# Ten expert groups in place of eleven, with the token rows of seven of them picked by a product

**Trace summary.** How to read it: one execution, slowest core, us unless ns; L and a number is a source line. 1 busy time by engine, 2 the same in 40 slices (tenths; PEclk the granted TensorE clock), 3 DMA queues, 4 the chain that set the end, 5 groups by cost and what they waited for, 6 DMA issues and landing times.

```text
span 911.4 us, 11774 instructions
## 1 busy us (share of the span) xinstructions
PE 872.4 (96%) x4813; PEld 545.3 (60%) x4813; DVE 361.2 (40%) x822; ACT 180.6 (20%) x368; POOL 93.1 (10%) x91
## 2 busy tenths in 40 slices
PE   6999899999999999899999999999989999899994
PEld 3446756766677774488868888877455333333331
DVE  5735846532133337555184533633264111101014
ACT  4126612100000000321224224440111111001001
POOL 0034242310110110300000000000200000000000
PEclk9999999999999999999999999999989999999998
DMA  9997776643334447023433222023968999999993
GB/s 365 427 419 280 289 312 260 249 160 128 127 148 176 185 184 277 0 93 104 173 129 148 93 94 93 9 93 129 429 273 314 364 413 423 418 421 423 418 416 122
DMA packets 24652, 218.29 MB, mean 239 GB/s; under 512 B 3657, under 2 KB 3937, under 8 KB 10002
## 3 DMA queue, kind: packets, MB, share of 16 engines
q1 hardware_dynamic: 21330, 205.76, 56.6%
q0 software_dynamic: 3264, 11.72, 3.5%
HBM read 218.65 MB, written 2.10 MB: 242 GB/s over the span
## 4 chain that ended last, share of the span: by engine, by line
PE 84%; DVE 5%; DMA 4%; SPq 3%; ACT 2%; issue 2%; DVEq 0%; ACTq 0%
PE psum L2435 12%; PE psum L2457 9%; PE psum L517 8%; PE psum L1459 7%; PE psum L471 6%; PE psum L2223 6%; DMA scr<-in_gates 4%; PE psum L1514 3%; PE psum L800 3%; PE psum L2416 3%; PE psum L2195 3%; PE psum L1483 3%; PE psum L2167 2%; PE psum L594 2%; SPq L2075 1%
## 5 line engine op out<-in xcount | busy, mean ns | idle before, releaser
L2435 PE MATMUL psum<-hT,ring 128*128 128x256 f32 x512 | 115.4, 379 | 1.1 <-issue 1.1
L2435 PEld LDWEIGHTS psum<-hT,ring 128*128 128x128 f32 x512 | 97.1, 190 | 26.7 <-issue 14.2
L517 PE MATMUL psum<-hT,ring 128*128 128x272 f32 x320 | 74.2, 393 | 0.0
L517 PEld LDWEIGHTS psum<-hT,ring 128*128 128x128 f32 x320 | 60.6, 190 | 12.9 <-issue 0.5
L2457 PE MATMUL psum<-scr 128*128 128x512 f32 x128 | 59.5, 592 | 0.0
L2896 DVE TENSOR_TENSOR scr<-ring 128x512 f32<-128x512 f32 x16 | 11.1, 692 | 121.6 <-PE psum L2457 121.6
L471 PE MATMUL psum<-hT,ring 128*128 128x256 f32 x256 | 58.6, 383 | 0.0
L2223 PE MATMUL psum<-ring,hT 128*128 128x512 f32 (+1 forms) x128 | 55.3, 596 | 2.2 <-ACT hT L2528 2.2
L1459 PE MATMUL psum<-ring,hT 128*32 128x512 f32 (+1 forms) x240 | 56.7, 594 | 0.6 <-DMA scr<-in_gates 0.6
L1459 PE MATMUL psum<-scr,hT 128*64 128x512 f32 (+1 forms) x192 | 51.8, 615 | 2.4 <-issue 2.4
L1868 DVE TENSOR_TENSOR scr<-psum,scr 128x256 f32<-128x256 f32 x11 | 4.7, 425 | 120.5 <-ACT scr L1628 120.5
(11 more groups left out here) (575 smaller groups left out, 1270.4 us busy)
## 6 DMA issues: line engine op xcount, KB each, us to landing
ring<-in_stream SPq DMA_DIRECT2D x54, 2048.0 KB, 9.0
ring<-in_gates SPq DMA_DIRECT2D x9, 2048.0 KB, 22.2
ring<-in_downs SPq DMA_DIRECT2D x14, 1024.0 KB, 21.3
scr<-in_gates SPq DMA_DIRECT2D x6, 2048.0 KB, 26.2
scr<-in_gates SPq DMA_DIRECT2D x8, 1024.0 KB, 23.9
scr<-in_downs SPq DMA_DIRECT2D x8, 1024.0 KB, 16.0
scr<-in_stream SPq DMA_DIRECT2D x3, 2048.0 KB, 18.9
rowB<-in_rows POOLq DMA_DIRECT2D x5, 1024.0 KB, 11.8
```

Source lines behind the costliest of these rows:

```text
L517: last = mm(psum[:, g % 4, 0:L2], w[:, k, m * P:(m + 1) * P], hT[:, k, :], start=(k == 0), stop=(k == KD - 1))
L2435: last = mm(psum[:, f if f < 4 else 0, 0:NT], w[:, k, m * P:(m + 1) * P], hT[:, k, META:L2], start=(k == 0), stop=(k == KD - 1))
```

**Old kernel.**

| | before |
|---|---|
| median of 3 (lowest to highest) | 910.9 us (907.94 to 912.36) |
| the profiled execution's own time | 913.34 us |
| its span | 911.4 us |
| PE busy, share of the span | 872.4 us, 96% |
| DVE, ACT, POOL busy | 40%, 20%, 10% |
| bytes read from HBM | 218.65 MB, 242 GB/s over the span |
| expert stage, 740 to 880 us: DMA share | 1.00 to 1.02, 415 to 425 GB/s |

**Task.**

```python
logits, weights = router(h)                       # 256 tokens, 1024 wide
for e in range(32):                               # gate, up: 1024 x 256, down: 256 x 1024, float32
    hid = silu(t @ w_gate[e]) * (t @ w_up[e])
    y += (hid * combine[:, e, None]) @ w_down[e]
out = layer_norm(ALPHA * h + y)
```

**Patch.**

`BIG` goes from 6 to 2: three pairs of ranked experts become one, five groups of four become six, and eleven groups become ten. From group 3 on (`PICKED`), a group's rows are no longer fetched by indirect DMA: VectorE writes a one-hot of places (`picks`), and TensorE multiplies the token rows by it, two token tiles for each of the eight column blocks. Indices are only made for groups 1 and 2. The order of the first six groups' sizes (pair, pair, pair, four, pair, four) is as before.

```diff
-BIG = 6
+BIG = 2
-PLACE_OF = (0, 1, 2, 3, 8, 4, 9, 5, 10, 6, 7)
+PLACE_OF = (0, 1, 2, 3, 9, 4, 5, 6, 7, 8)
...
+        PICKED = 3
+        picked = arena(1824, T, P)
...
-        LATE = 6
+        LATE = NP - 5
...
             def gather(p):
+                if p >= PICKED:
+                    pe.wait_ge(S.pick, p - PICKED + 1)
+                    pe.wait_ge(S.yv, 2 * (p - 1))
+                    for k in range(KD):
+                        for t in range(T):
+                            last = mm(psum[:, k // 4, (k % 4) * P:(k % 4 + 1) * P], X[:, t, k * P:(k + 1) * P],
+                                      picked[:, t, :], start=(t == 0), stop=(t == T - 1))
+                    last.then_inc(S.xg, 1)
+                    return
...
+            def picks(p):
+                shift = past[:, 12:16]
+                dve.wait_ge(S.xg, p)
+                step(v.tensor_scalar(shift, place, -float(P * PLACE_OF[p]), None, ALU.add))
+                for t in range(T):
+                    last = v.tensor_scalar(picked[:, t, :], C("iota", 0, P), shift[:, 2 * t:2 * t + 1], None, ALU.is_equal)
+                step(last)
+                for t in range(T):
+                    last = v.scalar_tensor_tensor(picked[:, t, :], C("iota", 0, P), shift[:, 2 * t + 1:2 * t + 2],
+                                                  picked[:, t, :], ALU.is_equal, ALU.add)
+                last.then_inc(S.pick, 1)
...
                 if p + 1 < NP:
                     scatter_rows(p + 1)
+                if PICKED <= p + 2 < NP:
+                    picks(p + 2)
...
-            for p in range(1, NP):
-                if p == FIXED // 2:
-                    pool.wait_ge(S.idx, 6)
+            for p in range(1, PICKED):
                 gather_rows(p)
```

More of the change, by code:

```diff
@@ L203, in build @@
             gram ab rd_mm rd_v rd_a u_mm uv landed8 s_mm sv vn_mm vn_v o_mm o_v os orv on on_tr
-            mod_ev flag sel xg xgv sct yv yh idx hrow xr0 landed9 perm entries
+            mod_ev flag sel xg xgv sct yv yh idx hrow xr0 landed9 perm entries pick
             """.split()
@@ L1806, in full_entries @@
                 step(v.tensor_scalar(low, ranks, BIG - 0.5, None, ALU.is_lt))
-                v.tensor_scalar(code[:, FIXED:NE], ranks, 32.0, 193.0, ALU.mult, ALU.add)
-                step(v.tensor_scalar(rise, ranks, 32.0, 832.0, ALU.mult, ALU.add))
+                v.tensor_scalar(code[:, FIXED:NE], ranks, 32.0, 1.0 + 64 * FIXED - 32 * BIG, ALU.mult, ALU.add)
+                step(v.tensor_scalar(rise, ranks, 32.0, 32.0 * RANKED, ALU.mult, ALU.add))
                 v.tensor_copy(code[:, 0:FIXED], C("code", 0, FIXED))
@@ L1828, in full_entries, with indices @@
                 assert steps[0] == ENTRY_STEPS
[L1830 to L1840, removed]
+            def indices():
+                early = slice(1, PICKED)
+                v.tensor_copy(table[:, early], psum[:, 3, early]).then_inc(S.idx, 1)
+                dve.wait_ge(S.idx, 1)
+                v.tensor_scalar(past[:, early], table[:, early], 0.5, 8192.0, ALU.is_lt, ALU.mult).then_inc(S.idx, 1)
+                dve.wait_ge(S.idx, 2)
+                v.scalar_tensor_tensor(gidx[:, early], table[:, early], -1.0, past[:, early], ALU.add, ALU.add)\
                     .then_inc(S.idx, 1)
@@ L1849, in dve_gathered @@
             dve.wait_ge(S.lg_mm, 4)
-            indices(1, 3)
+            indices()
             choice_weights()
@@ L1877, in dve_gathered @@
                     dve.wait_ge(S.lg_mm, 5)
-                    indices(3, 11)
+                    v.tensor_copy(table[:, 0:22], psum[:, 4, 0:22]).then_inc(S.idx, 1)
+                    dve.wait_ge(S.idx, 4)
                     scatter_rows(0)
```

**After the run.** New time over old: 1.0071, so slower.

The changed kernel takes 918.29 us (median of six runs, 913.85 to 920.86) against 910.2 us (six runs, 906.53 to 912.5) for the kernel before: a ratio of 1.0071, 95% interval 1.0041 to 1.0100. It is slower, by 0.7% by this ratio and by 8.1 us (0.9%) by the medians, outside the stated range of 902 to 914 us.

The account below looks back on a forecast made before the run. The prediction took the full DMA streaming expert weights to bound the kernel: 3.8 us saved on row gathers, 1 us added for idle DMA, about -2.8 us in sum, giving 908.0 us, range 902.0 to 914.0.

Parts of the forecast that it names:

- The DMA sets the end, TensorE only waits for weights late in the stream, later delays are covered by weights in flight: Expert stage after 690 us: DMA full from 720 us at 414 GB/s; the chain waits 32.01 us for the last weights.
- A gather by products costs 2.7 us more: Each of seven gathers on TensorE: estimated 3.7 us at full clock, where 8 transposes took 1.02 us.
- One group fewer buys little: TensorE saves about 7.0 us of gate and up, 3.4 scatter, 3.6 down, but only waited for weights late in the stream.
- 1.6 MB of rows leave the DMA, 3.8 us: Software DMA queue: eight of ten row gathers go, some 1.6 MB, saving 3.8 us at 414 GB/s.
- Late slots leave the DMA idle at 735 to 743 us, 1 to 3 us: Group three's gather delays slot release by 2.7 us with little queued; 1 to 3 us of idle DMA, not made up.
- The way to slower that I named: Gathers take 5.8 us, slots come 4.8 us late, DMA idles 8 us against 3.8 saved: 915 us; slower overall: 0.16.
- The dense path: Runs if over two ranked experts exceed 32 tokens: far over 1000 us, one chance in twenty.

**Why the prediction was wrong.**

The main cause of the measured outcome: in the expert stage TensorE had next to no idle time left, and the change makes its work longer on balance. Seven gathers by products add 19.3 us, 18 keep-warm products (their result is never used, they only keep TensorE's clock up) add 7.95 us ahead of group six, and one group fewer takes off 15.4 us. The 18 products tip it: with these alone taken out the changed kernel took 909.64 us instead of 918.29 us, where the kernel before, beside it, took 911.22 us. Taking out the seven gathers in their place, with all rows fetched by indirect DMA, brought it to 912.52 us.

- **"The DMA sets the end, TensorE only waits for weights late in the stream, later delays are covered by weights in flight": the step that failed.** I read it from the DMA's full share (1.00 to 1.02) and from 32.01 us of a weight's landing in the chain, and so TensorE's added work got no term in the sum. The DMA was full, but TensorE was too: between the start of the second group's gate and up and the end of the last one's, 187 us, it waited at most 3.0 us for weights. The 32.01 us are no such wait. They count from the issue; the transfer is 1 MB, some 2.5 us by itself at the 418 GB/s that were moved at 850 to 890 us (an estimate), and the DMA was full with other weights meanwhile. TensorE waited 0.6 us for it. So nearly all that is added to TensorE beyond 3.0 us comes out at the end: the eleven groups of before with gathers by products took 929.48 us, 18.3 us more for 22.0 us added. The Trainium skill, "Perfetto Trace Analysis", section "Optimization Strategy", says to look for the gaps between an engine's slices in the stretch in question and for what they wait on. Done for TensorE on the trace of before, this gives the 3.0 us, too little to cover seven gathers.
- **What was not in the sum: the keep-warm products.** The diff's line `LATE = NP - 5` was passed over. `LATE` decides when the scatter moves behind the down product, and also from which group on keep-warm products stand between the gates. With ten groups it became 5, group six became a group of four, and 48 records became 66. No weight was awaited there: with the 18 taken out, the next gate and up began at once, and the stretch up to the last gate and up was 7.9 us shorter.
- **"A gather by products costs 2.7 us more": right.** It took 3.77 us against 1.02 us, 2.75 each, 19.3 us for seven; I had estimated 3.7 us. The Trainium skill, "Perfetto Trace Analysis", section "Transposes", asks for the transpose operation instead of a standard matmul where something is to be transposed. Here a gathered group's 8 transposes took 1.02 us and the products, which also select the rows and save their fetch, 3.77 us; no run makes the same transpose by a standard matmul. That these 2.7 us would be covered by weights in flight failed with the first step.
- **"One group fewer buys little": wrong in the same way.** It takes some 15.4 us out of TensorE's chain, and it pays for most of the products. With gathers by products and no keep-warm products ahead of group six, ten groups took 909.64 us and eleven 929.48 us. Little is bought only where weights end last: with ten groups, all rows by indirect DMA and the 18 keep-warm products left in, the kernel took 912.52 us, and TensorE waited 9.5 us for weights.
- **"1.6 MB of rows leave the DMA, 3.8 us": the bytes were right, the gain was not.** 1.71 MB are gone from the software queue, but the stream ended by 885 us with TensorE at work until 890 us. Time saved on a resource that does not end last is not seen.
- **"Late slots leave the DMA idle at 735 to 743 us, 1 to 3 us": it happened and did not matter.** At 720 to 745 us the stream moved 350 GB/s in place of 411, at a DMA share of 0.93 for 1.01, some 2 us. With group six's keep-warm products out, that stretch was as slow (356 GB/s), and the kernel was 8.7 us faster.
- **The way to slower that I named** (gathers of 5.8 us, an idle DMA of 8 us, 915 us) comes near the measured time by luck: the gathers ran at full clock in 3.77 us, and the loss was on TensorE. The dense path did not run.

What stays open: the saving in the DMA's bytes was not measured by itself, and the spread of the changed kernel's six runs, 913.85 to 920.86 us, was not traced, as only the fastest was profiled.

**What to carry to other kernels.**

A DMA that is full and a chain that names a long transfer do not show that the DMA alone sets the end of a stage: add up how long the busiest engine waited for data, and if that sum is small, price every product the change puts on that engine in full. Products that only keep a clock up count as busy in that sum and can hide a wait: with all 66 of them out of the changed kernel it took 907.33 us, and up to 14.5 us of their time became waits for weights. When a constant changes in a diff, look up every place that reads it; here one number moved the scatter and also added 8 us of products that nobody needs. Products that keep a clock up are free only where the engine would have waited, so they have to be tied to a wait and looked at again when the order of the work changes.

**What the hardware showed beside.**

The clock around the router differed between runs of nearly the same instructions. In the profile of before it was granted 0.50 (1.2 GHz) at 680 to 684 us, after a stretch in which TensorE had been busy 2.23 of 4 us (672 to 676 us), and the first group's gather took 5.82 us. In the changed kernel's profile it stayed at 1.00, though TensorE was busy 2.56 of 4 us at 668 to 672 us, and the same gather took 3.81 us. With the gathers by products in eleven groups it took 5.93 us. What decides between the two is not shown. Of the changed kernel's six runs, the slower ones show the lower mean granted clock over the whole span (0.987 to 0.991 at 917 to 921 us, 0.994 to 0.996 at 914 to 915 us).

Groups of four and pairs cost TensorE the same: 64 records of gate and up with 32 places each took 7.00 us, 32 records with 64 places 7.02 us. So a group, not an expert, is what TensorE pays for, and this is why fewer groups help it.
